# Products of ones with old keys placed around seven norms of a transformer kernel

**Trace summary.** One profiled execution on the slowest core, in us unless ns is written; L12 is line 12 of the kernel. 1 busy time (PEld: TensorE's weight loads), 2 busy tenths in 40 slices (PEclk: granted clock), 3 DMA queues, 4 the chain that ended last, 5 costly groups with the idle time before them and its releaser, 6 DMA issues.

```text
span 3410.8 us, 42954 instructions
## 1 busy us (share of the span) xinstructions
PE 3273.5 (96%) x16122; PEld 2710.4 (79%) x16122; DVE 2087.5 (61%) x2890; ACT 1213.3 (36%) x1782; POOL 0.2 (0%) x4
## 2 busy tenths in 40 slices
PE   8989999999999998999999999999999899999997
PEld 5878998787778887877778887787888777778886
DVE  4777886655587776656465555856444645555445
ACT  3654434444222223344332222534222245542221
POOL 0000000000000000000000000000000000000000
PEclk9999999999999998999999999999999889999998
DMA  7554552211334552211223222222332221122321
GB/s 241 187 190 148 182 181 81 67 52 62 111 130 137 174 194 75 93 50 50 75 80 98 98 92 92 81 80 87 105 96 96 81 68 50 50 80 99 99 94 68
DMA packets 99193, 356.10 MB, mean 104 GB/s; under 512 B 10712, under 2 KB 11872, under 8 KB 99040
## 3 DMA queue, kind: packets, MB, share of 16 engines
q1 hardware_dynamic: 98752, 352.92, 31.6%
q10 hardware_dynamic: 288, 1.05, 0.1%
HBM read 351.83 MB, written 2.10 MB: 104 GB/s over the span
## 4 chain that ended last, share of the span: by engine, by line
PE 91%; DVE 6%; ACT 2%; issue 1%; DMA 0%; DVEq 0%; ACTq 0%; SPq 0%
PE ring L1540 25%; PE ring L1541 25%; PE ring L1542 25%; PE bank L1540 2%; PE bank L1541 2%; PE bank L1542 2%; DVE scr L2397 1%; DVE h_lo L2405 1%; PE bank L1581 1%; PE ring L1610 1%; DVE w_lo L2346 1%; PE ring L1827 1%; PE ring L1797 1%; PE ring L1826 1%; ACT w_hi L844 1%
## 5 line engine op out<-in xcount | busy, mean ns | idle before, releaser
L1540 PE MATMUL ring<-h_hi,w_hi 128*128 128x512 f32 (+1 forms) x2896 | 1090.0, 376 | 36.9 <-DVE h_lo L2405 23.3
L1541 PE MATMUL ring<-h_lo,w_hi 128*128 128x512 f32 (+1 forms) x2896 | 1075.6, 371 | 0.0
L1542 PE MATMUL ring<-h_hi,w_lo 128*128 128x512 f32 (+1 forms) x2896 | 1074.5, 371 | 0.0
L2346 DVE TENSOR_TENSOR w_lo<-raw,w_hi 128x1024 fp32r<-128x1024 f32 x598 | 731.1, 1225 | 361.5 <-ACT w_hi L844 344.3
L844 ACT ACTIVATE w_hi<-raw 128x1024 fp32r<-128x1024 f32 x598 | 630.0, 1055 | 729.7 <-PE ring L1542 690.4
L1540 PEld LDWEIGHTS ring<-h_hi,w_hi 128*128 128x128 f32 x2896 | 555.6, 192 | 154.3 <-issue 40.8
L1542 PEld LDWEIGHTS ring<-h_hi,w_lo 128*128 128x128 f32 x2896 | 556.1, 192 | 92.0
L1541 PEld LDWEIGHTS ring<-h_lo,w_hi 128*128 128x128 f32 x2896 | 557.4, 192 | 85.5
L1540 PE MATMUL ring<-y_hi,w_hi 128*128 128x512 f32 (+1 forms) x1328 | 489.5, 369 | 10.3 <-DVE z L2614 7.5
L1541 PE MATMUL ring<-y_lo,w_hi 128*128 128x512 f32 (+1 forms) x1328 | 486.4, 366 | 0.0
L1542 PE MATMUL ring<-y_hi,w_lo 128*128 128x512 f32 (+1 forms) x1328 | 486.2, 366 | 0.0
(11 more groups left out here) (352 smaller groups left out, 3137.1 us busy)
## 6 DMA issues: line engine op xcount, KB each, us to landing
raw<-ws SPq DMA_DIRECT2D x614, 512.0 KB, 3.3
z<-ws SPq DMA_DIRECT2D x48, 512.0 KB, 4.3
x<-x_t SPq DMA_DIRECT2D x1, 2048.0 KB, 11.3
out_t<-x SPq DMA_DIRECT2D x1, 2048.0 KB, 7.3
xc<-ctx_t SPq DMA_DIRECT2D x1, 1024.0 KB, 8.4
z<-ropes ACTq DMA_DIRECT2D x2, 512.0 KB, 4.4
mat<-mats SPq DMA_DIRECT2D x1, 320.0 KB, 7.7
vec<-vecs SPq DMA_DIRECT2D x1, 216.5 KB, 2.6
```

What stands on the lines that cost most here:

```text
L1540: nc.tensor.matmul(o, a_hi, b_hi, start=start, stop=False)
L1541: nc.tensor.matmul(o, a_hi, b_lo, start=False, stop=False)
L1542: return nc.tensor.matmul(o, a_lo, b_hi, start=False, stop=stop)
L2346: nc.vector.tensor_tensor(w_lo[:, u, :], raw[:, u, :], f(w_hi[:, u, :]), ALU.subtract).then_inc(w_ready, 1)
```

**Starting point.**

| | before |
|---|---|
| median of 3 runs | 3412.92 us (3411.18 to 3414.05) |
| profiled execution: time, span | 3412.61 us, 3410.8 us |
| PE busy | 3273.5 us, 96% of the span |
| DVE busy | 2087.5 us, 61% |
| ACT busy | 1213.3 us, 36% |
| mean granted clock of PE | 0.969 |
| share of the chain that ended last | PE 91%, DVE 6%, ACT 2% |

**Task.**

```python
def rms_norm(x, g):
    xf = x.astype(jnp.float32)
    y = xf * lax.rsqrt(jnp.mean(xf * xf, axis=-1, keepdims=True) + EPS)
    return (y * g.astype(jnp.float32)).astype(x.dtype)

def modulate(x, g, shift, scale):
    return rms_norm(x, g) * (1 + scale) + shift

# first block, per layer and stream (norm2 is the one in the second line)
x = x + gt1 * merge_branches(...)
x = x + gt2 * sq_relu_mlp(modulate(x, g_norm2[l], sh2, sc2), w_ff1[l], w_ff2[l])

# second block, per layer
h = _rmsnorm(x, pre_mix_g[layer])
h = _ab_mixer(h, ...) if layer % 2 == 0 else _mlstm_mixer(h, ...)
x = x + _rmsnorm(h, post_mix_g[layer])
h = _swiglu(_rmsnorm(x, pre_ffn_g[layer]), ...)
x = x + _rmsnorm(h, post_ffn_g[layer])
```

**Modification.** Before the sums, between sums and spread, and after the spread, `column_norm` now multiplies a 128 x 128 block of ones with 512 columns of `kv`, 11, 4 and 8 times. The result goes to the ring's slot of tile `first + 1`, which nothing reads before a later product overwrites it; a wait ahead of the first makes sure that the slot's last tile has been read. The numbers of products are the same at all seven joints.

```diff
+WARM = (11, 4, 8)
...
-            def column_norm(T, is_summed, spread):
-
+            def keep_warm(first, n):
+
+                for _ in range(n):
+                    nc.tensor.matmul(ring[:, (first + 1) % R, :], ones_r[:, :], kv[:, 11, :], start=True, stop=True)
+
+            def column_norm(first, T, is_summed, spread):
+
+                pe.wait_ge(post, first + 2)
+                keep_warm(first, WARM[0])
                 column_sums(T, is_summed, 2)
                 C.next(root_ready, T // P)
+                keep_warm(first, WARM[1])
                 spread_rstd(T, spread)
+                keep_warm(first, WARM[2])
...
-                    column_norm(length(stream), summed(kind, layer, stream),
+                    column_norm(first, length(stream), summed(kind, layer, stream),
                                 ring[:, 0, :] if kind == "post_ffn" else bank[0])
```

**Effect.** The kernel needs nearly the same time, 0.24% less.

The change took 3406.24 us against 3413.70 us for the kernel before, measured side by side: ratio 0.9976, 95% interval [0.9968, 0.9985]. Single executions of the changed kernel lie between 3400.82 and 3409.57 us, of the kernel before between 3408.33 and 3419.3 us. The execution profiled after the change took 3402.76 us, with a span of 3401.0 us and a mean granted clock of 0.981 where it was 0.969.

A forecast was written before the change was run, and what follows sets the result against it. PE's waits and half-clock sums and spread at the joints were taken to be on the path, with DVE setting the pace behind. 0.8 + 0.4 + 1.6 + 1.6 + 1.6 + 1.0 - 0.8 = 6.2 us, taken as 6: 3407 us, range 3398 to 3414.

The forecast's parts named there:

- Time and sum: Whole kernel: 6.2 us saved over the seven joints, taken as 6, giving 3407 us; faster by over 0.2% had 0.42.
- What holds the clock: In a joint's three PE waits, 2.74, 1.08 and 2.47 us, the added products should keep the clock from falling.
- Only sums and spread shrink: Behind the joint DVE sets the pace, so the saving stays small: 0.8 us at the first main norm2.
- Single joints: Savings: 0.8 us first main norm2, 0.4 first pre_mix, 1.5 to 1.7 second norm2 and each post_ffn, about 1 second pre_mix.
- The cost of the clock: At the joints half clock costs 1.65 times full clock, so the spread's 2.07 us would be about 1.25.
- The context joint: At the joint with tiles half as wide, waits are shorter than the products, losing about 0.8 us.
- that the products fit into the waits, so that nothing is delayed: Per joint, 11, 4 and 8 products take about 2.5, 0.9 and 1.8 us, inside waits of 2.74, 1.08, 2.47.
- The way to slower: Clock falls despite the products, which overrun waits; up to 27 us over seven joints, half hidden, 3426 us; slower 0.09.

**Why the prediction was right in its sum, and which of its steps missed.**

The main cause of the 0.24%: 11 products of 512 columns ahead of the sums keep TensorE's clock at 2.4 GHz through a wait of 2.3 to 2.8 us. So the sums (at most 1.05 us instead of up to 1.88) and the spread behind them (1.16 us instead of up to 2.09) run at full clock at five of the six main joints, and about half of the 64 sums at the sixth, the second pre_mix. With the 11 alone the kernel took 3406.39 us, with all three groups 3406.24 us, with the 4 and 8 alone 3414.78 us, against 3413.6 to 3413.7 us before.

- **Time and sum, held, in part by errors that cancel.** Forecast were 3407 us and 6.2 us saved at the joints; measured were 3406.24 us, and 6.6 us at the joints by the traces. The second pre_mix gave 0.4 us more than forecast, and the context joint took 0.4 us more. The whole gain by the medians is 7.5 us; the rest lies within what half-clock stretches elsewhere did to single executions (from -3.2 to +4.7 us). Of the chances given, a gain of over 0.2% had 0.42 and a time within 0.2% had 0.49; the measured 0.24%, with an interval of 0.15 to 0.32%, does not decide between the two.
- **What holds the clock, borne out.** The step was that 512-column products in the waits keep the clock up. Float32 products of one column, filling the waits nearly as long, did not: every main spread still took 2.07 or 2.08 us, also where PE idled for less than 0.2 us before the sums and before the spread, and the kernel was slower by 0.14%. The Trainium skill, "TensorE: Matmul & The Clock Gate", section "HAM oscillation — how this bites in real kernels", says that a kernel whose waits let the clock fall pays for it again after each one. This trace agrees: before the change the spread ran at half clock, wholly or in part, at all six main joints, 1.61 to 2.09 us each.
- **Only sums and spread shrink, borne out.** The step was that DVE sets the pace behind a joint. With the clock at 1.00 there, DVE was busy for 2.00 of 2 us and PE for 1.35. At the first main norm2 the gap from the spread's last instruction to the first product changed by 0.14 us only (2.89 to 2.75, from start to start), and of the 0.91 us saved at the joint 0.89 were still there 80 us behind it: the products behind it, now at full clock from the first, added nothing.
- **Single joints.** Forecast were 0.8 us at the first main norm2, 1.6 at the second, 0.4 at the first pre_mix, 1.6 at the last post_ffn, and 2.6 for the first post_ffn with the second pre_mix; measured were 0.9, 1.7, 0.4, 1.7 and 3.0. At the second pre_mix the clock held for part of the 64 sums, as forecast: 10.51 us instead of 13.83.
- **The cost of the clock, a little too low.** The forecast took half clock to cost 1.65 times the time of full clock, from groups of eight sums. The instructions of the sums start 0.11 us apart at 1.00 and 0.21 us at 0.50, a ratio of 1.9, and the spread came down to 1.16 us where 1.25 was forecast.
- **The context joint, mis-sized.** Forecast was a loss of 0.8 us, measured 1.2: PE's wait ahead of the sums was only 1.2 us there, and the 11 take 2.8 us. Left out at that joint alone, the loss was gone (5.28 us for the joint instead of 6.47).
- **The step that failed: that the products fit into the waits, so that nothing is delayed.** At five main joints it held: the sums started at most 0.12 us later than before, counted from the product ahead of them. At the second pre_mix it failed. The forecast had the 64 sums late there and only some of them at full clock. They started 1.45 us later behind the post_ffn spread, which cost nothing, as they ended no later than with the 11 alone. What the forecast did not have are the 4 products behind the sums: since the clock has fallen by then, they take 2.05 us in a wait that had been about 1.1 us, and the next spread starts 0.6 us late.
- **What the prediction did not see: that the 4 and the 8 earn nothing.** It priced the three groups together. With the 4 and the 8 left out the six main joints cost in sum the same: 59.0 us with all three groups, 59.0 with the 11 alone. At four main joints the spread follows soon enough after the 11 to run at full clock anyway; the 0.4 us that the later groups save at the second main norm2 they lose again at the second pre_mix. The 4 and the 8 were not left out one at a time.
- **The way to slower, not met.** The forecast rival, that the clock falls in spite of the products, did not come about. (Its 4.9 us for the 11 at half clock should be 5.0, twice 2.5, which changes nothing.) But its price is real: with the 4 and 8 alone the clock had fallen before they came, the 4 took 2.05 us instead of 1.18, and the spread waited for them.

**What to carry to other kernels.**

Where short waits sit between small TensorE steps on the path, put products of many columns into the first wait, sized to end just before the awaited result arrives. Look for the gain in the small steps behind that wait: the kernel's own products after the joint gained nothing here, because DVE fed them. Size each joint by its own wait: the same count that fits a wait of 2.7 us costs 1.2 us in one of 1.2 us. Price each group of added products alone, since one may do all the work and the others only add delay.

**What was not expected of the hardware.**

- A TensorE that is busy all the time can lose its clock and stay at 1.2 GHz: 64 sums of one column ran for 13.83 us at 0.50 before the change, and with it the clock fell about 3.6 us into them, with PE busy for 2.00 of 2 us. 32 such instructions in 3.6 us, in the first block's ff stage, were followed by a fall in one execution and by none in another.
- Such one-column sums depend on the clock as much as wide products do: their instructions start 0.11 us apart at 1.00 and 0.21 us at 0.50, 512-column products 0.23 and 0.43 us.
